# VectorE takes the sine products and the low halves of rotated keys and queries from GpSimd; pair sums and a decay step move earlier

## What was changed

VectorE waits for the swap's DMA itself and does the sine product just ahead of its sum. It also forms the low halves of `kc`, `qd` and `kd` rotations, where it formed those of `qc` before: for these panels after the middle part of the slot and before the evacuation of the slot's second tile. GpSimd does neither. Two of the pair sums are placed one slot earlier (slots 14 and 15 for 15 and 16), and the first `falls` of the scan, in slot 17, is placed before ScalarE's second evacuation of that slot and no longer after it.

```diff
-PAIR_AT = {SLOT[("z", 1)]: 0, SLOT[("z", 1)] + 1: 1, SLOT[("qc", 0)]: 2, SLOT[("qc", 1)]: 3}
+PAIR_AT = {SLOT[("z", 0)]: 0, SLOT[("z", 1)]: 1, SLOT[("qc", 0)]: 2, SLOT[("qc", 1)]: 3}
...
                     if p in SSD_SLOT[:-1]:
                         falls(SSD_SLOT.index(p) + 1)
+                    if p + 1 == SSD_SLOT[0]:
+                        falls(0)
...
                 def after(p):
-                    if p + 1 == SSD_SLOT[0]:
-                        falls(0)
...
                 def rotated(p):
                     if p > 0 and PANELS[p - 1][0] in ROTATED:
                         n = rope_index(p - 1)
+                        dve.wait_ge(s["rope_dma"], at("rope_dma", 64 * (n + 1), layer))
+                        tt(rswap, rswap, sinT.unsqueeze(1).to_broadcast([P, 2, S]), ALU.mult).then_inc(s["rope_sin"], 1)
                         dve.wait_ge(s["rope_sin"], at("rope_sin", n + 1, layer))
                         tt(rcos, rcos, rswap, ALU.add).then_inc(s["rope_done"], 1)
...
                         tt(rlo, rcos, rhi, ALU.subtract).then_inc(s["rope_lo"], 2)
+                    elif p > 0 and PANELS[p - 1][0] in ROTATED:
+                        kind, i = PANELS[p - 1][0:2]
+                        n = rope_index(p - 1)
+                        dve.wait_ge(s["rope_hi"], at("rope_hi", 2 * n + 2, layer))
+                        if kind == "qd":
+                            dve.wait_ge(s["m_acc"], at("m_acc", 8, layer))
+                            dve.wait_ge(s["rope_stack"], at("rope_stack", stacked_after(n - 1), layer))
+                        hi = {"kc": kC, "qd": qD[i % 2], "kd": kD[i % 2]}[kind]
+                        for t in range(2):
+                            own = slice(HD * t, HD * t + HD)
+                            dst = {"kc": kloC[own, t], "qd": rlo[own], "kd": kloD[i % 2][own, t]}[kind]
+                            tt(dst, rcos[own], hi[own, t], ALU.subtract).then_inc(s["rope_lo"], 1)
...
-                def rope(p):
...
-                def rotated_lo(p):
...
-                    if p > 0 and PANELS[p - 1][0] in ROTATED:
-                        rope(p - 1)
-                        if PANELS[p - 1][0] != "qc":
-                            rotated_lo(p - 1)
```

## What the kernel has to compute

```python
def _apply_rope(x, cos, sin):
    half = x.shape[-1] // 2
    ...
    x1, x2 = xf[..., :half], xf[..., half:]
    return jnp.concatenate([x1 * c - x2 * s, x2 * c + x1 * s], axis=-1)
...
q = _apply_rope(q.reshape(bsz, s, DIFF_HEADS, 2, HEAD_DIM), cos, sin)   # x: 1 x 512 x 1024
k = _apply_rope(k.reshape(bsz, s, DIFF_HEADS, 2, HEAD_DIM), cos, sin)
...
seg = cs_t[..., :, None] - cs_t[..., None, :]
decay = jnp.exp(jnp.where(causal, seg, -jnp.inf))                      # SSD scan
```

## The kernel as it stood

| | before |
|---|---|
| median of 3 runs | 1871.9 us (1870.61 to 1875.15) |
| profiled execution, its own time | 1872.03 us |
| its span | 1870.2 us |
| TensorE busy | 1834.9 us (98%) |
| VectorE busy | 1336.3 us (71%) |
| ScalarE busy | 1070.9 us (57%) |
| GpSimd busy | 340.2 us (18%) |
| granted TensorE clock | 0.997 |
| VectorE subtraction of 128x384 to float16, mean | 551 ns |
| VectorE subtraction of 128x256 to float16, mean | 1382 ns |

### One profiled run, no edit

One profiled execution on the slowest core, in us unless ns is written; L12 is line 12 of the kernel. 1 busy time (PEld: TensorE's weight loads), 2 busy tenths in 40 slices (PEclk: granted clock), 3 DMA queues, 4 the chain that ended last, 5 costly groups with the idle time before them and its releaser, 6 DMA issues.

```text
span 1870.2 us, 29605 instructions
## 1 busy us (share of the span) xinstructions
PE 1834.9 (98%) x11608; PEld 1019.9 (55%) x11608; DVE 1336.3 (71%) x1727; ACT 1070.9 (57%) x2044; POOL 340.2 (18%) x212
## 2 busy tenths in 40 slices
PE   7999999999999999999999999999999999999998
PEld 4446664445555565556454466544556555555663
DVE  6777687778737788667467877887776478775763
ACT  5785466456435666555368745654664356675541
POOL 0322022211112332000003230221110223320000
PEclk9999999999999999999999999999999999999999
DMA  5224234367435555433423242245663445444441
GB/s 196 91 90 142 91 125 143 111 158 169 136 107 140 152 131 148 128 138 129 131 69 135 72 161 101 103 143 139 167 157 123 141 122 158 124 132 114 158 146 46
DMA packets 171253, 241.59 MB, mean 129 GB/s; under 512 B 136464, under 2 KB 137706, under 8 KB 150634
## 3 DMA queue, kind: packets, MB, share of 16 engines
q1 hardware_dynamic: 171114, 239.69, 43.0%
HBM read 187.15 MB, written 4.26 MB: 102 GB/s over the span
## 4 chain that ended last, share of the span: by engine, by line
PE 72%; DVE 9%; ACT 7%; issue 5%; POOL 3%; SPq 2%; DMA 2%; DVEq 0%; ACTq 0%; POOLq 0%
PE PS L718 71%; DVE X L1642 2%; DVE wsp L1639 1%; ACT wsp L1194 1%; POOL X L2153 1%; DVE M L1639 1%; DMA X<-X 1%; POOL T L2153 1%; POOL Y L2153 1%; DVE Y L1642 1%; SPq L685 1%; ACT X L1283 1%; SPq L617 1%; PE PS L1006 1%; DVE Y L1902 1%
## 5 line engine op out<-in xcount | busy, mean ns | idle before, releaser
L718 PE MATMUL PS<-hT,wsp 128*128 128x512 f16 (+3 forms) x4680 | 994.1, 370 | 6.8 <-DVE wsp L1639 4.8
L718 PEld LDWEIGHTS PS<-hT,wsp 128*128 128x128 f16 x4680 | 450.5, 98 | 509.0 <-issue 13.7
L1639 DVE SCALAR_TENSOR_TENSOR wsp<-stage,wsp 128x2048 f16<-128x2048 f32 (+2 forms) x184 | 349.3, 1902 | 64.8 <-ACT wsp L1194 46.1
L718 PE MATMUL PS<-ys,wsp 128*128 128x512 f16 x1536 | 341.4, 379 | 0.0
L1194 ACT ACTIVATE wsp<-stage 128x2048 f16<-128x2048 f32 x124 | 235.5, 1899 | 17.3 <-PE PS L718 16.8
L718 PEld LDWEIGHTS PS<-ys,wsp 128*128 128x128 f16 x1536 | 149.2, 98 | 173.6 <-issue 3.4
L718 PE MATMUL PS<-wsp,hT 128*128 128x256 f16 x1728 | 193.2, 273 | 0.0
L718 PEld LDWEIGHTS PS<-wsp,hT 128*128 128x128 f16 x1728 | 168.5, 98 | 22.8 <-issue 2.3
L2153 POOL TENSOR_TENSOR X<-X,K 128x1024 f32<-128x1024 f32 x26 | 64.6, 2483 | 460.9 <-DMA X<-X 460.9
L1642 DVE TENSOR_TENSOR X<-X 128x256 f32<-128x256 f32 (+3 forms) x78 | 75.9, 990 | 61.1 <-POOL X L2153 54.2
L1283 ACT ACTIVATE X<-PS 128x512 f32<-128x512 f32 (+1 forms) x88 | 50.9, 592 | 107.8 <-PE PS L718 85.8
(11 more groups left out here) (217 smaller groups left out, 2287.3 us busy)
## 6 DMA issues: line engine op xcount, KB each, us to landing
stage<-panels SPq DMA_DIRECT2D x152, 1024.0 KB, 5.0
X<-X SPq DMA_DIRECT2D x120, 128.0 KB, 2.4
X<-panels SPq DMA_DIRECT2D x8, 1024.0 KB, 4.8
xres<-x SPq DMA_DIRECT2D x8, 512.0 KB, 5.3
Y<-sums SPq DMA_DIRECT2D x8, 512.0 KB, 5.6
M<-sums SPq DMA_DIRECT2D x8, 512.0 KB, 5.6
Y<-T SPq DMA_DIRECT2D x32, 128.0 KB, 2.6
Y<-Y SPq DMA_DIRECT2D x24, 128.0 KB, 3.6
```

The lines of the kernel that those rows point to most:

```text
L718: return pe.matmul(o, a, b, start=start, stop=stop, skip_group_check=True)
L1639: return dve.scalar_tensor_tensor(out=o, in0=a, scalar=c, in1=b, op0=op0, op1=op1)
```

## On the chip

The kernel now needs 0.79% less time.

The changed kernel took 1857.7 us (median of four runs, 1855.6 to 1860.6) against 1872.5 us for the kernel before (four runs, 1870.6 to 1875.2): a ratio of 0.9921, with a 95% interval of 0.9902 to 0.9939, or 14.8 us less. The prediction was 1868.5 us and its range began at 1863.5 us, so it had the direction and missed the size.

The account below looks back on a forecast made before the run. The prediction took TensorE, busy 98% of the span, as the bound. 1 to 2 us from the heads' waits and 2 us at the scan made 3 to 4 us less: 1868.5 us, range 1863.5 to 1873.5 us.

Parts of the forecast that it names:

- the first reason for the latter: Ahead of the scan: ScalarE's eight decay operations, 2.43 us, directly ahead of the first exponential, move ahead of an evacuation.
- 1 to 2 us from those four waits: Differential heads: TensorE's four waits behind GpSimd, 7.0 us in all, were to shrink by 1 to 2 us.
- the sum 1.2 us earlier: In each rotation's slot, the rotation's sum was to come about 1.2 us earlier.
- 15 us of VectorE's time back: VectorE's 16 subtractions of 128x256, slow beside GpSimd's low halves, were to give back an estimated 15 us.
- about as long: VectorE's schedule in sum: 76 us more work, against 54.2 us of lost waiting and 15 us given back.
- 76 less 15: VectorE's added products and low halves, 76 us, and the 15 us expected back from its 128x256 subtractions.
- GpSimd's being free when the reciprocal comes: Differential heads: GpSimd was to be free when a head pair's reciprocal comes; part of the 1 to 2 us gain.
- Smaller waits: TensorE's smaller waits in the stages the change touches, some 2 to 3 us beside the 10 us of larger ones.
- 1 us per layer: Waits at the scan's start, from moved decay operations and a pair sum leaving VectorE's crowded slot: 2 us in all.
- The way to a slower time: Low halves ahead of the second evacuation hold back a PSUM bank or weight split: 0.5 us in 12 attention slots, 1878 us.

Follow-up runs that it names:

- the padded product: Kernel with only the sine products moved to VectorE, plus two subtractions of constants on VectorE ahead of each product, about 1.1 us; 1867.1 us.
- idle operations: Changed kernel, plus GpSimd subtracting constants into a tile nobody reads, where it formed low halves before; 1879.5 us.

## Looking back

### Why the prediction was right about the sign and wrong about the size

**The main cause of the 14.8 us** is that VectorE does the rotation's sine product itself, in 1.22 us for GpSimd's 2.36 to 2.48. With that alone the kernel took 1861.8 us against 1872.2, 10.4 of the 14.8. It works in good part by way of a collision. Before, ScalarE's high halves and VectorE's split of the next weights were both started by the end of the rotation's sum and ended together; GpSimd's low half then began just ahead of a small subtraction of VectorE, of 128x256, and held it for 1.9 us in eight slots (2345 ns in place of 420). With the product moved, the sum came earlier, none of the 16 subtractions was held (419 ns in the mean), and TensorE's waits for the normalised heads fell from 7.0 to 2.2 us. The shorter product itself is shown to bring about half of the 10.4 us: with constants subtracted ahead of it, so that it took as long as GpSimd's, the kernel took 1867.1 us, six subtractions were held again, and 5.3 of the 10.4 us were gone. Why the other half stayed was not isolated. The traces show two candidates: the swaps of a head's halves by DMA, which land up to 2.8 us earlier, and six VectorE operations of 2.4 to 2.6 us, held by GpSimd's sine products before, that take 0.35 to 0.5 us without them. The second cause is the new order at the scan's start: with it taken back, the changed kernel took 4.8 us more, 1862.5 against 1857.7 us, and no run of the one was as fast as the slowest of the other.

**That the time would fall** was right, and so were the places, the differential heads and the scan's start, and the first reason for the latter.

**"1 to 2 us from those four waits"** is the step that failed most. The waits fell by 5.4 us in the changed kernel. The prediction had the parts in hand: it put the sum 1.2 us earlier, and it saw that the small subtractions were slow beside GpSimd and reckoned 15 us of VectorE's time back (measured: 22.1 us fell to 6.7 us, 15.4 less). But it set this against the added work as a sum over the kernel, and called the schedule "about as long". In the slots ahead of a head's end the hold of 1.9 us, the earlier sum and GpSimd's late end all lay on one chain to TensorE. The sum belonged there, for one slot at a time. It was off as a sum over the kernel as well: VectorE's busy time rose by 38 us and not by 61 (76 less 15), as the scaling of the attention weights, which GpSimd's products had held, gave 10.5 us back and other groups less.

**Who gives the 15 us back** was put down to the wrong part. The prediction gave it to the move of the low halves. The kernel with only the sine product moved has it too (6.7 us for the 16 operations), while GpSimd goes on forming them. On top of the moved product, the moved low halves brought nothing that could be measured (1862.5 against 1861.8 us, the scan's order as before in both); alone they cost 7.0 us. GpSimd's being free when the reciprocal comes was therefore no gain by itself.

**Smaller waits and the clock** were not in the sum. The prediction put the smaller waits in the stages that the change touches at 2 to 3 us; in the trace of the kernel before they are 5.0 us, and all are gone after the change. In the attention stages four more waits of TensorE vanished, 0.79, 0.68, 0.33 and 0.19 us, 2.0 in all. By their releasers (ScalarE behind a reciprocal of VectorE, and a transposing DMA) VectorE's lateness had been handed on to them; that is a reading of the trace. And the half-speed stretch (1.2 in place of 2.4 GHz) behind the 2.15 us wait of layer 2, 1.7 us, did not occur. The granted clock was 0.69 and 0.88 in the two 4 us windows from that wait on, and 1.00 in both after the change.

**"1 us per layer" at the scan** was mis-sized, and named the wrong wait. The kernel with that part taken back is 4.8 us slower, so it is 2.4 us per layer. The wait of 1.6 us per layer for the first states stayed whole. What went were 0.7 us for the convolved tile, behind a VectorE that had a pair sum in that slot, and 0.6 us for the low half of the first decay matrix: the decay step starts at 220.3 and no longer at 226.3 us, and the first exponential at 225.4 in place of 228.8. These two account for 2.6 of the 4.8 us. With the starts of the same matmuls set side by side, before and after the change, 1.8 us per layer arise there, so about 0.5 us per layer shows as a slower pace and not as idle time. The rest, some 1 us, is within what single runs differ by: one half-speed stretch, which comes at a wait for weights in some runs and not in others, is 1.7 us.

**The way to a slower time** that the prediction gave, low halves ahead of the second evacuation holding up the attention slots, exists in place and not in kind. With the low halves moved alone the kernel took 1879.2 us. But no bank and no weight split was held back to speak of (TensorE's waits for weights were 5.0 us against 4.8); the late reciprocal lengthened the waits for the heads from 7.0 to 9.3 us, and half-speed stretches followed all four of them. That the time is close to the 1878 us named is luck. In the whole change the earlier sum pays for it.

### What to carry to other kernels

Where an operation takes several times as long as its shape says, look in the timeline for the one on the other engine that it runs beside, and ask which of the two would come first if either chain were a microsecond shorter: a small shift can remove the whole hold, and with it the waits that follow from slot to slot. Sum added and removed work slot by slot along the chain that ends in the wait, not over the kernel. And where a change has parts, each engine's relief should be tried by itself: here one part brought 10 us, another nothing that could be measured, and that same part without its partner cost 7. A gain that hangs on which of two operations starts first is also a fragile one: a few hundredths of a microsecond decide it, and the next change to the order may bring the hold back.

### What the runs showed of the hardware

- GpSimd's operation does not slow a VectorE subtraction of two SBUF tiles by a share; it stops it: 2343 to 2358 ns in place of 420, in 14 cases of two kernels (that before, and that with the padded product), and 1547 ns in two cases beside idle operations of 1335 and 1339 ns. It works in the other direction as well: with the idle operations of 64x684 on GpSimd and the low halves on VectorE, the former took 1319 to 1339 ns at the shortest, 2183 to 2195 ns in 28 of 54 cases, and up to 3252 ns.
- Which is stopped turns on less than a tenth of a microsecond. Ahead of a held subtraction GpSimd's low half had started 0.07 or 0.08 us before. Where it had started only 0.01 or 0.02 us before (in six slots of the two kernels with the product on VectorE and the low halves on GpSimd), the subtraction took its 420 ns.
- Scaling a tile of 128x256 in SBUF by a value for each row (one tile as input), 353 ns alone, took 2418 to 2493 ns in the five cases in which it started 0.01 to 0.09 us behind a product on GpSimd.
- An idle time of TensorE had a stretch at 1.2 in place of 2.4 GHz behind it in some cases and not in others, and its length does not settle which. Before the change, one of 2.15 us at 1624.7 us did, and one of 2.36 us at 649.5 us did not. With the padded product one of 1.92 us did; with idle work on GpSimd those of 3.58 and 3.86 us in layer 2 did not. The stretch behind the 2.15 us cost 1.7 us, nearly as much as the wait.
- The landing of a swap (four transfers that exchange the halves of each head) varies by 2 us. In the slot ahead of the second head of layer 2, before the change, 63 of the 64 completion signals of the four transfers were in by 1612.5 us and the last at 1614.5, and GpSimd's product started at 1614.55. With only the product moved, all 64 were in within 2.1 us; with the padded product the last came 2.0 us behind the 63rd again.
